# Weight stream of a decoder layer: every second transfer issued by GpSimd instead of SyncE

## The chip, the cores and the metric

The program runs on the 8 cores of one Trainium2 chip, the same program on each core with its own data; there is no traffic between the cores. The metric is the device time in microseconds of the slowest core. A core has TensorE (PE), VectorE (DVE), ScalarE (ACT), GpSimd (POOL) and SyncE (SP), which wait for each other by semaphores, and 16 DMA engines, which copy between HBM and SBUF what the other engines issue.

## The reference

One decoder layer on 256 tokens of width 2048, float32: a mixer with two attentions side by side, cross-attention into 256 memory tokens, and a mixer that retrieves single-neuron experts. Each is followed by a layer norm over `ALPHA * x + sublayer(x)`.

```python
def hybrid_mixer(x, w_in, ...):
    proj = x @ w_in
    y_nsa = nsa_attention(proj[..., :OFF_NSA_KV], ...) @ w_branch_nsa
    y_mla = mla_attention(proj[..., OFF_MLA_Q:OFF_MLA_KV], ...) @ w_branch_mla
    mg = jax.nn.sigmoid(proj[..., OFF_MERGE:]).reshape(B, T, N_BRANCHES, D)
    return (mg[:, :, 0] * y_nsa + mg[:, :, 1] * y_mla) @ w_mix_out

def memory_attention(x, mem, w_q, w_k, w_v, w_o):
    ...
    p = jax.nn.softmax(jnp.einsum('bthd,bmhd->bhtm', q, k).astype(jnp.float32), axis=-1)
    o = jnp.einsum('bhtm,bmhd->bthd', p.astype(v.dtype), v).reshape(B, T, MEM_HEADS * MEM_HEAD_DIM)
    return o @ w_o

def peer_ffn(x, w_query, sub_keys, expert_u, expert_v):
    ...
    experts = e1 * PEER_N_KEYS + e2          # 16 of 16384 for each token and each of 8 heads
    act = jax.nn.gelu(jnp.einsum('chkd,cd->chk', expert_u[e_c], x_c))
    return jnp.einsum('chk,chkd->cd', g_c * act, expert_v[e_c])
```

## The kernel before

Each core computes 32 of the 256 tokens. What attention needs of all tokens (keys and values, the compressed keys, the latent) every core computes for itself, so every core reads every weight once: `STREAM` lists 185 units of 128 x 2048 float32 (1 MiB), in the order in which TensorE uses them. After the stream come 64 gathers (`GATHERED`): for four pairs of heads, 8 of expert rows `u` and 8 of expert rows `v`, each 128 rows of 8 KB (1 MiB), picked by indices that VectorE has computed for the pair (`choose`, semaphore `chosen`).

The stages, by units: `small` (0: rotary key and gates), `cmp`, `ks`, `vs` (keys and values, each a heavy product over all 256 tokens, woven with light units q, w1 of the own tokens), r0, r1 (37 to 44), `ckv` (45 to 54) with n0, n1, then n2, n3, the latent attention (`uk`, `uv`) with the gate units a and b, `mk` and nb, `mv` and mb, mix0 to mix3 (143 to 158), the first norm, mv/mq (159 to 164), memory attention, mo (165 to 168), the second norm, pq (169 to 184), then per pair the choice and the gathers. VectorE makes the dot products of the `u` rows (L1290), TensorE the weighted sums of the `v` rows with diagonal matrices (L865).

A planner (`slots_of_units`) gives each unit one of 18 slots of SBUF: a ring of 10 and 8 more that are open only while their tensors are not alive. Where two neighbouring slots are free it makes one transfer of two units (`WIDTH[u] == 2`, 2 MiB, rows of 16 KB for each partition), otherwise one of 1 MiB with rows of 8 KB. That makes 102 transfers. `FREE_AFTER[u]` is the unit whose use frees the slot, negative at the start. In the opening the transfers of units 0, 1, 2, 4, 6, 8, 10 and 12 wait for nothing; unit 13 waits for unit 1, unit 15 for unit 3.

SyncE issues, in order, x_all (L457), x_own (L458), the transfer of unit 0, five constants (L472), and then all the stream's transfers, each behind the wait for its slot (L469; the memory tokens at L463 in between). It waits on `used`, which TensorE raises after the last matmul of each unit. TensorE waits on `unit_in[slot]` for the landing (`landed`), a count of 16 for each transfer into that slot, and uses the units strictly in the order of the stream.

GpSimd clears two tiles, waits for the bias row (L1324), writes it to HBM, reads it back in four windows (L1328), waits for the rotated queries (`rope_ready`) and a transpose, loads five late constants (L1333), and then issues the gathers (L1340), each behind `chosen` of its pair and the wait for its slot, on the semaphores `rows_in[slot]`.

Of the kernel before, what the change touches and what calls it, by code (L numbers as in the profile page):

```python
# [26 lines left out]
P = 128  # L27
D = 2048
KD = D // P
T = 256  # L30
# [136 lines left out]
SLOT, FREE_AFTER, WIDTH = slots_of_units()  # L167


def issue_of(unit):  # L170
    return unit if unit in WIDTH else unit - 1


def landings(unit):

    first = issue_of(unit)
    return SLOT[first], sum(SLOT[u] == SLOT[first] for u in WIDTH if u <= first)


def bucket_rows(core):  # L180
# [47 lines left out]
def layer_kernel(nc, a, out):  # L228
    ctx = ExitStack()
    with ctx:  # L230
# [188 lines left out]
        def place(unit):  # L419

            return slots[SLOT[unit]]

        def wait_slot_free(eng, unit):

            last = FREE_AFTER[unit]
            if last < 0:
                return
            by_dve = 0 if last < WEIGHT_UNITS else dots_before(last)
            if last >= WEIGHT_UNITS and GATHERED[last - WEIGHT_UNITS][1] == "u":
                eng.wait_ge(dotted, by_dve)  # L430
            else:
                eng.wait_ge(used, last + 1 - by_dve)

        def gather_landed(eng, gather):

            unit = GATHER_UNIT[gather]
            before = SLOT[WEIGHT_UNITS:unit].count(SLOT[unit])
            eng.wait_ge(rows_in[SLOT[unit]], 16 * (before + 1))
            return place(unit)

# [13 lines left out]
        @block.sync  # L454
        def _(sp):

            sp.dma_start(x_all[:, :, :], a["x_all"]).then_inc(x_in, 16)  # L457
            sp.dma_start(x_own[:, :, :], a["x_own"]).then_inc(own_in, 16)  # L458
            for u in range(WEIGHT_UNITS):
                if u == MEM_FROM:  # L460

                    sp.wait_ge(used, max(n for n in range(u) if SLOT[n] in SLOT_MEM) + 1)
                    sp.dma_start(mem_t[:, :, :], a["mem_t"]).then_inc(mem_in, 16)  # L463
                if u in WIDTH:
                    wait_slot_free(sp, u)
                if u not in WIDTH:
                    continue
                rows = a["stream"][u * P * UNIT:(u + WIDTH[u]) * P * UNIT].rearrange("(p c) -> p c", p=P)
                sp.dma_start(wide[SLOT[u]] if WIDTH[u] == 2 else place(u), rows).then_inc(unit_in[SLOT[u]], 16)  # L469
                if u == 0:  # L470
                    for dst, src in const_loads:
                        sp.dma_start(dst, src).then_inc(const_in, 16)  # L472
            sp.wait_ge(normed, 1)
            sp.dma_start(out, res3[:, :]).then_inc(stored, 16)
            sp.wait_ge(stored, 16)

        @block.tensor
        def _(pe):
            def landed(name, m=0):

                unit = UNIT_AT[name, m]
                slot, count = landings(unit)
                pe.wait_ge(unit_in[slot], 16 * count)
                return place(unit)

            def wait_empty(b, stage):
# [832 lines left out]
        def _(pool):  # L1319
            pool.memset(flat[:, :, :, :], 0.0).then_inc(cleared, 1)  # L1320
            pool.memset(ones[:, :], 1.0).then_inc(cleared, 1)

            wait_taken(pool, "att0", "bias")
            pool.dma_start(bias_rows, bias_row[:, :]).then_inc(bias_out, 16)  # L1324
            pool.wait_ge(bias_out, 16)
            for h in range(GRP):
                window = bass.AP(bias_rows.tensor, h * ROW, [[1, TOK], [GRP * ROW, STEPS], [1, T]])
                pool.dma_start(bias[h * TOK:(h + 1) * TOK, :, :], window).then_inc(bias_in, 16)  # L1328

            pool.wait_ge(rope_ready, 1)  # L1330
            wait_taken(pool, "att1", "kpet")
            for dst, src in late_loads:
                pool.dma_start(dst, src).then_inc(late_in, 16)  # L1333
            for gather in GATHERED:
                pair, table, j = gather
                unit = GATHER_UNIT[gather]
# [95 lines left out]
```

## Time and profile before

| | us |
|---|---|
| median of 3 runs (lowest, highest) | 807.68 (807.16, 808.68) |
| the profiled execution | 806.66 |
| its span, slowest core | 804.9 |
| its spans over the cores | 802.9 to 804.9 |

| engine | busy us | share |
|---|---|---|
| PE | 520.5 | 65% |
| PEld | 236.5 | 29% |
| DVE | 201.2 | 25% |
| POOL | 88.3 | 11% |
| ACT | 56.9 | 7% |

HBM is read at 332 GB/s over the span (266.88 MB). An execution's time is a little more than its longest span. Times within the trace are in us from the start of the span of the slowest core; L469 is a line of the kernel before. A DMA has three times in the trace: the issue on the issuing engine, the packets on the 16 DMA engines, and the landing, when its semaphore is full. PE is TensorE's matmuls, PEld its weight loads, which overlap them.

### The profile page before, as it was taken

Reading aid. Unit: us, or ns where it says so; the run is one execution under the profiler, and the core shown is the slowest. Engines: PE = TensorE matmul, PEld = TensorE weight load, DVE = VectorE, ACT = ScalarE, POOL = GpSimd, SP = SyncE. Lnnn points to the kernel's source line nnn. Section 1 sums busy time; section 2 is a strip of 40 time slices with the busy share of each in tenths; the row PEclk is TensorE's granted clock in tenths of the full one; section 3 lists DMA queues with packets and bytes.
Section 4 is the critical chain, followed back from the end, with each engine's and each line's share of the span. In section 5 each row is a group of like instructions: output and inputs, shape, how many; then the busy total and the mean of one; then the engine's idle time right before and its main releaser. Section 6 shows DMA issues by size and latency. Waiting matters only on the chain.

```text
span 804.9 us, 7333 instructions; the slowest of 8 cores (802.9 to 804.9 us)
## 1 busy us (share of the span) xinstructions
PE 520.5 (65%) x3160; PEld 236.5 (29%) x3160; DVE 201.2 (25%) x471; ACT 56.9 (7%) x138; POOL 88.3 (11%) x80
## 2 busy tenths in 40 slices
PE   1999999789786764679778464586844132406134
PEld 1876753333342321247422011132322000000000
DVE  0101000221231110100000001044559854170531
ACT  0000000210321100000000000011212000000000
POOL 1010000001000000000000000000051777223000
PEclk9999999899998887899969766698857575555555
DMA  8999999999999999999999999999999999999993
GB/s 267 334 331 323 336 345 343 342 340 342 324 350 335 347 341 347 342 344 341 343 340 346 342 344 338 346 341 344 340 333 329 341 346 338 341 333 342 344 338 116
DMA packets 26208, 267.64 MB, mean 333 GB/s; under 512 B 3622, under 2 KB 4107, under 8 KB 4672
## 3 DMA queue, kind: packets, MB, share of 16 engines
q1 hardware_dynamic: 15984, 199.15, 72.6%
q0 software_dynamic: 9616, 67.85, 24.8%
q8 instruction: 25, 0.41, 0.2%
q10 hardware_dynamic: 576, 0.18, 0.1%
q14 instruction: 7, 0.06, 0.0%
HBM read 266.88 MB, written 0.28 MB: 332 GB/s over the span
## 4 chain that ended last, share of the span: by engine, by line
DMA 50%; PE 35%; DVE 10%; ACT 2%; issue 1%; another core or an unknown queue 1%; POOL 0%; SPq 0%; POOLq 0%; DVEq 0%; ACTq 0%
DMA t_ring<-stream 19%; DMA t_ring<-peer_v,t_experts 17%; DMA t_ring_x<-stream 14%; PE big L563 9%; PE big L576 9%; PE acc L528 8%; PE big L701 2%; PE big L865 1%; DVE t_ring L1290 1%; PE acc L550 1%; PE fold L517 1%; PE big L624 1%; PE att L595 1%; ACT t_probs L901 1%
## 5 line engine op out<-in xcount | busy, mean ns | idle before, releaser
L865 PE MATMUL big<-t_ring,t_diag 128*32 128x512 f32 x160 | 35.3, 986 | 118.0 <-DVE t_diag L1298 79.6
L528 PE MATMUL acc<-t_ring,t_x_own 128*32 128x512 f32 x424 | 60.8, 665 | 26.6 <-DMA t_ring<-stream 26.6
L1340 POOL DMA_INDIRECT t_ring<-peer_u,t_experts x20 | 29.1, 1457 | 429.9 <-DVE t_experts L1272 397.9
L1022 DVE STREAM_TRANSPOSE t_partial<-acc 128x512 f32<-128x512 f32 (+1 forms) x37 | 25.9, 699 | 198.3 <-PE acc L528 177.7
L1290 DVE CUSTOM_DVE_ANT_0 t_ring<-t_ring,t_x_rep 128x2048 f32<-128x2048 f32 x20 | 45.7, 2291 | 66.4 <-DMA t_ring<-peer_u,t_experts 66.4
L563 PE MATMUL big<-t_x_all,t_ring 128*128 128x256 f32 x224 | 52.7, 396 | 0.0
L865 PEld LDWEIGHTS big<-t_ring,t_diag 128*32 128x32 f32 x160 | 4.6, 137 | 147.0 <-DVE t_diag L1298 82.3
L563 PEld LDWEIGHTS big<-t_x_all,t_ring 128*128 128x128 f32 x224 | 43.8, 198 | 9.8 <-issue 3.7
L576 PE MATMUL big<-t_ring,t_x_all 128*128 128x512 f32 x96 | 42.8, 599 | 0.0
L528 PE MATMUL acc<-t_ring,t_y_sum 128*32 128x512 f32 x96 | 19.5, 949 | 20.3 <-DMA t_ring<-stream 20.3
L528 PE MATMUL acc<-t_ring,t_o_mla 128*32 128x512 f32 x104 | 18.1, 825 | 12.4 <-DMA t_ring<-stream 12.4
L576 PEld LDWEIGHTS big<-t_ring,t_x_all 128*128 128x128 f32 x96 | 17.7, 190 | 25.1 <-issue 25.1
L528 PEld LDWEIGHTS acc<-t_ring,t_x_own 128*32 128x32 f32 x424 | 10.7, 113 | 46.7 <-issue 30.6
L701 PE MATMUL big<-t_ring,t_x_all 128*128 128x64 f32 x64 | 13.9, 422 | 16.2 <-DMA t_ring<-stream 16.2
L1340 POOL DMA_INDIRECT t_ring<-peer_v,t_experts x20 | 20.7, 1035 | 25.3 <-PE big L865 20.6
L576 PE MATMUL big<-t_ring,t_mem_t 128*128 128x512 f32 x48 | 22.6, 626 | 1.0 <-DMA t_ring<-stream 1.0
L563 PE MATMUL big<-t_mem_t,t_ring 128*128 128x256 f32 x96 | 22.2, 391 | 0.7 <-DMA t_ring<-stream 0.7
L563 PEld LDWEIGHTS big<-t_mem_t,t_ring 128*128 128x128 f32 x96 | 18.7, 198 | 5.0 <-DMA t_ring<-stream 1.6
L517 PE MATMUL fold<-t_partial,t_fold_m 128*32 128x128 f32 (+1 forms) x296 | 17.4, 307 | 4.0 <-DVE t_partial L1022 4.0
L1290 DVE CUSTOM_DVE_ANT_0 t_ring_x<-t_ring_x,t_x_rep 128x2048 f32<-128x2048 f32 x8 | 18.3, 2291 | 4.0 <-DMA t_ring_x<-peer_u,t_experts 4.0
L517 PEld LDWEIGHTS fold<-t_partial,t_fold_m 128*32 128x32 f32 x296 | 9.2, 120 | 34.0 <-issue 17.8
L528 PE MATMUL acc<-t_ring,t_o_nsa 128*32 128x512 f32 x104 | 14.3, 669 | 6.7 <-DMA t_ring<-stream 6.7
(289 smaller groups left out, 579.5 us busy)
## 6 DMA issues: line engine op xcount, KB each, us to landing
t_ring<-stream SPq DMA_DIRECT2D x67, 2048.0 KB, 33.0
t_ring_x<-stream SPq DMA_DIRECT2D x9, 2048.0 KB, 34.0
t_ring_mem<-stream SPq DMA_DIRECT2D x7, 2048.0 KB, 31.1
t_ring_out<-stream SPq DMA_DIRECT2D x6, 1024.0 KB, 40.9
t_ring<-stream SPq DMA_DIRECT2D x5, 1024.0 KB, 22.1
t_ring_mid<-stream SPq DMA_DIRECT2D x4, 1024.0 KB, 29.0
t_ring_flat<-stream SPq DMA_DIRECT2D x4, 1024.0 KB, 31.6
t_x_all<-x_all SPq DMA_DIRECT2D x1, 2048.0 KB, 10.7
```

The lines of the kernel that those rows point to most:

```text
L517: mm = pe.matmul(dst[i * TOK:(i + 1) * TOK, 0:blocks * TOK], fold_m[:, :], turned[:, :, i, :], start=True, stop=True)
L528: mm = pe.matmul(acc[lit(name) % 2][j * TOK:(j + 1) * TOK, :], tokens[:, GRP * m + j, :], w[:, j * 512:(j + 1) * 512], start=m == 0, stop= ...
L550: mm = pe.matmul(acc[lit(name) % 2][j * TOK:(j + 1) * TOK, 0:CMP_HID], flat[:, kv, pos, :], w[:, i * CMP_HID:(i + 1) * CMP_HID], start=pos ...
L563: mm = pe.matmul(big[b // 2][:, b % 2 * T:(b % 2 + 1) * T], w[:, j * 512 + b * P:j * 512 + (b + 1) * P], x[:, k, :], start=k == 0 and b % ...
L576: mm = pe.matmul(big[t][:, :], x[:, k, t * P:(t + 1) * P], w[:, j * 512:(j + 1) * 512], start=k == 0, stop=k == KD - 1)
L595: mm = pe.transpose(dst[:, b * P:(b + 1) * P], src[:, b * P:(b + 1) * P], ident[:, :])
L624: pe.matmul(big[1][:, 0:P], v, probs_t[:, (2 * b + t) * P:(2 * b + t + 1) * P], start=b == 0 and t == 0, stop=False)
L701: mm = pe.matmul(big[0][:, t * ROPE:(t + 1) * ROPE], x_all[:, k, t * P:(t + 1) * P], w[:, k * P:k * P + ROPE], start=k == 0, stop=k == KD - 1)
L865: mm = pe.matmul(big[1][q * TOK:(q + 1) * TOK, :], diag[:, pair % 2, j, :], rows[:, q * 512:(q + 1) * 512], start=pair + j == 0, stop=pair ...
L1022: dve.transpose(partial[:, n % 2, 0:cols], acc[n % 2][:, 0:cols]).then_inc(acc_taken[n % 2], 1)
L1290: dve.tensor_tensor_reduce(rows, rows, x2_rep[:, :], 1.0, 0.0, ALU.mult, ALU.add, dots[:, pair, j:j + 1]).then_inc(dotted, 1)
L1340: pool.indirect_dma_start(place(unit), None, a["peer_" + table], bass.IndirectOffsetOnAxis(ap=experts[:, pair, j:j + 1], axis=0)).then_inc ...
```

## The change

The stream's 102 transfers are numbered in order; of those from the fourth on every second is issued by GpSimd (`BY_POOL`: units 4, 8, 12, 15, 19, 23, ...), the others by SyncE as before. There are 50 of the one and 52 of the other. Slots, widths, waits for slots and TensorE's order stay. A transfer of GpSimd's counts on `rows_in[slot]`, which the gathers use later, so `landings` counts for each engine by itself and `gather_landed` adds the stream's landings of the slot.

In GpSimd's program the bias round trip stands ahead of its first stream transfer that waits for a slot (unit 15), and the late loads ahead of its first one whose slot is freed by a unit behind the last `ckv` unit (unit 67). The gathers stand behind all of them.

```diff
--- before.py
+++ after.py
@@ -167,6 +167,10 @@
 SLOT, FREE_AFTER, WIDTH = slots_of_units()
 
 
+ISSUES = sorted(u for u in WIDTH if u < WEIGHT_UNITS)
+BY_POOL = ISSUES[3::2]
+
+
 def issue_of(unit):
     return unit if unit in WIDTH else unit - 1
 
@@ -174,7 +178,8 @@
 def landings(unit):
 
     first = issue_of(unit)
-    return SLOT[first], sum(SLOT[u] == SLOT[first] for u in WIDTH if u <= first)
+    by_pool = first in BY_POOL
+    return by_pool, SLOT[first], sum(SLOT[u] == SLOT[first] for u in ISSUES if u <= first and (u in BY_POOL) == by_pool)
 
 
 def bucket_rows(core):
@@ -431,10 +436,15 @@
             else:
                 eng.wait_ge(used, last + 1 - by_dve)
 
+        def load_of(u):
+
+            rows = a["stream"][u * P * UNIT:(u + WIDTH[u]) * P * UNIT].rearrange("(p c) -> p c", p=P)
+            return wide[SLOT[u]] if WIDTH[u] == 2 else place(u), rows
+
         def gather_landed(eng, gather):
 
             unit = GATHER_UNIT[gather]
-            before = SLOT[WEIGHT_UNITS:unit].count(SLOT[unit])
+            before = SLOT[WEIGHT_UNITS:unit].count(SLOT[unit]) + sum(SLOT[u] == SLOT[unit] for u in BY_POOL)
             eng.wait_ge(rows_in[SLOT[unit]], 16 * (before + 1))
             return place(unit)
 
@@ -461,12 +471,10 @@
 
                     sp.wait_ge(used, max(n for n in range(u) if SLOT[n] in SLOT_MEM) + 1)
                     sp.dma_start(mem_t[:, :, :], a["mem_t"]).then_inc(mem_in, 16)
-                if u in WIDTH:
-                    wait_slot_free(sp, u)
-                if u not in WIDTH:
+                if u not in WIDTH or u in BY_POOL:
                     continue
-                rows = a["stream"][u * P * UNIT:(u + WIDTH[u]) * P * UNIT].rearrange("(p c) -> p c", p=P)
-                sp.dma_start(wide[SLOT[u]] if WIDTH[u] == 2 else place(u), rows).then_inc(unit_in[SLOT[u]], 16)
+                wait_slot_free(sp, u)
+                sp.dma_start(*load_of(u)).then_inc(unit_in[SLOT[u]], 16)
                 if u == 0:
                     for dst, src in const_loads:
                         sp.dma_start(dst, src).then_inc(const_in, 16)
@@ -479,8 +487,8 @@
             def landed(name, m=0):
 
                 unit = UNIT_AT[name, m]
-                slot, count = landings(unit)
-                pe.wait_ge(unit_in[slot], 16 * count)
+                by_pool, slot, count = landings(unit)
+                pe.wait_ge((rows_in if by_pool else unit_in)[slot], 16 * count)
                 return place(unit)
 
             def wait_empty(b, stage):
@@ -1320,17 +1328,24 @@
             pool.memset(flat[:, :, :, :], 0.0).then_inc(cleared, 1)
             pool.memset(ones[:, :], 1.0).then_inc(cleared, 1)
 
-            wait_taken(pool, "att0", "bias")
-            pool.dma_start(bias_rows, bias_row[:, :]).then_inc(bias_out, 16)
-            pool.wait_ge(bias_out, 16)
-            for h in range(GRP):
-                window = bass.AP(bias_rows.tensor, h * ROW, [[1, TOK], [GRP * ROW, STEPS], [1, T]])
-                pool.dma_start(bias[h * TOK:(h + 1) * TOK, :, :], window).then_inc(bias_in, 16)
-
-            pool.wait_ge(rope_ready, 1)
-            wait_taken(pool, "att1", "kpet")
-            for dst, src in late_loads:
-                pool.dma_start(dst, src).then_inc(late_in, 16)
+            after_bias = min(u for u in BY_POOL if FREE_AFTER[u] >= 0)
+            after_late = min(u for u in BY_POOL if FREE_AFTER[u] > LAST["ckv"])
+            for u in BY_POOL:
+                if u == after_bias:
+                    wait_taken(pool, "att0", "bias")
+                    pool.dma_start(bias_rows, bias_row[:, :]).then_inc(bias_out, 16)
+                    pool.wait_ge(bias_out, 16)
+                    for h in range(GRP):
+                        window = bass.AP(bias_rows.tensor, h * ROW, [[1, TOK], [GRP * ROW, STEPS], [1, T]])
+                        pool.dma_start(bias[h * TOK:(h + 1) * TOK, :, :], window).then_inc(bias_in, 16)
+                if u == after_late:
+                    pool.wait_ge(rope_ready, 1)
+                    wait_taken(pool, "att1", "kpet")
+                    for dst, src in late_loads:
+                        pool.dma_start(dst, src).then_inc(late_in, 16)
+                if FREE_AFTER[u] >= 0:
+                    pool.wait_ge(used, FREE_AFTER[u] + 1)
+                pool.dma_start(*load_of(u)).then_inc(rows_in[SLOT[u]], 16)
             for gather in GATHERED:
                 pair, table, j = gather
                 unit = GATHER_UNIT[gather]
```

## Rows read from the trace of the kernel before

**Rows 1.** The page's slices: 40 equal parts of the span, DMA busy tenths and GB/s.

```profile
DMA  8999999999999999999999999999999999999993
GB/s 267 334 331 323 336 345 343 342 340 342 324 350 335 347 341 347 342 344 341 343 340 346 342 344 338 346 341 344 340 333 329 341 346 338 341 333 342 344 338 116
```

**Rows 2.** The page's DMA queues: packets, MB, share of 16 engines.

```profile
q1 hardware_dynamic: 15984, 199.15, 72.6%
q0 software_dynamic: 9616, 67.85, 24.8%
```

**Rows 3.** Stretches: length, busy us and count per engine, clock, DMA share, GB/s.

```profile
2.00:16.00 14.00, 0.00 (x0) 0.00 (x0) 0.43 (x1) 1.28 (x1) 0.69 (x2) 1.00 0.91 278
16.00:240.00 224.00, 209.26 (x1182) 122.03 (x1183) 31.14 (x106) 23.29 (x63) 5.67 (x10) 0.97 1.00 339
240.00:560.00 320.00, 221.90 (x1361) 88.52 (x1359) 45.27 (x105) 17.88 (x41) 0.00 (x0) 0.82 1.00 343
...
586.00:602.00 16.00, 10.23 (x96) 4.23 (x96) 14.92 (x64) 1.67 (x5) 12.21 (x13) 0.79 0.97 336
604.00:620.00 16.00, 7.67 (x68) 4.82 (x60) 11.06 (x47) 5.66 (x12) 0.94 (x1) 0.62 0.99 331
620.00:780.00 160.00, 42.70 (x208) 5.85 (x208) 76.67 (x81) 2.12 (x5) 52.17 (x48) 0.54 0.99 340
```

**Rows 4.** TensorE's waits, 16 to 240 and 244 to 524 us: total, times, longest.

```profile
PE big L701 <- DMA t_ring<-stream: 16.5, 1, 16.5
...
PE acc L528 <- DMA t_ring<-stream: 63.3, 20, 8.2
```

**Rows 5.** Line L469, the stream's issues: ns min/median/max, first and last start; landing.

```profile
L469 SPq DMA_DIRECT2D t_ring<-stream x72: 327/328/1963, 1.7 to 555.8; - x72
...
DMA to landing us min/median/max: 14.8/32.1/47.7
```

**Rows 6.** Timeline of SyncE, 0 to 60 us: start, us, what, count.

```profile
6.42 6.81 SPq L469 DMA_DIRECT2D t_ring<-stream  x5
...
42.22 10.31 SPq L469 DMA_DIRECT2D t_ring<-stream  x3
```

**Rows 7.** Timeline of GpSimd, 0 to 60 us.

```profile
2.49 0.21 POOL L1321 MEMSET t_ones<- 128x128 f32 x1
...
40.35 2.26 POOL L1328 DMA_DIRECT2D t_bias<-bias_rows  x4 [6.58 <-DMA bias_rows<-t_bias_row]
```

**Rows 8.** Timeline of GpSimd, 540 to 600 us: the first gather.

```profile
584.62 1.02 POOL L1340 DMA_INDIRECT t_ring<-peer_u,t_experts  x1 [397.94 <-PE acc L528]
```

**Rows 9.** Line L1340, the gathers' issues from 622 to 636 us.

```profile
L1340 POOL DMA_INDIRECT t_ring<-peer_u,t_experts x3: 1905/1912/2242, 622.7 to 629.7; - x3
```

**Rows 10.** Timeline of SyncE, 548 to 556 us, and two landings of L469 (issues 552.17, 554.29).

```profile
552.17 0.33 SPq L469 DMA_DIRECT2D t_ring_out<-stream  x1
554.29 1.79 SPq L469 DMA_DIRECT2D t_ring<-stream  x2
...
DMA to landing us min/median/max: 36.5/36.5/36.5
...
DMA to landing us min/median/max: 43.8/43.8/43.8
```

**Rows 11.** Line L469, one issue at a time: at 81.9 and at 89.9 us.

```profile
L469 SPq DMA_DIRECT2D t_ring<-stream x1: 328/328/328, 81.9 to 81.9; - x1
DMA to landing us min/median/max: 24.2/24.2/24.2
...
L469 SPq DMA_DIRECT2D t_ring<-stream x1: 328/328/328, 89.9 to 89.9; - x1
```

**Rows 12.** Timeline of TensorE, 515 to 572 us: the last mix units.

```profile
517.51 3.64 PE L528 MATMUL acc<-t_ring,t_y_sum 128*32 128x512 f32 x16 [4.81 <-DMA t_ring<-stream]
```

**Rows 13.** DMA queue of GpSimd, 41 to 56 and 620 to 780 us: packets, MB, share.

```profile
q0 software_dynamic: 192, 0.52, 13.0%
...
q0 software_dynamic: 7459, 54.32, 98.8%
```

## The prediction

> **What bounds the kernel now.** I read the slices of the page first: the DMA row stands at 9 in nearly every slice and the rate at 320 to 350 GB/s from the second to the last but one [rows 1]. Then the queues: SyncE's hardware queue carries 199 MB, GpSimd's software queue 68 MB, nearly all of it the gathers at the end [rows 2]. The reader is to see a kernel that is a pipe of 267.6 MB: whatever keeps the 16 DMA engines busy leaves the time alone, whatever lets them run dry or move fewer bytes per us adds to it one for one, down to the few us at both ends.
>
> The table by stretch says at what rate the pipe runs [rows 3]: 278 GB/s in the first 14 us, 339 to 240 us, 343 with SyncE's queue alone to 560 us, 336 in the 16 us in which both queues have work, 331 just after, and 340 in the gathers with GpSimd's queue alone. Next, who waits for whom. Up to 240 us TensorE waits for data once, 16.5 us for the first unit, then not again; later it waits for stream units again and again (20 waits, 63 us on the largest line) [rows 4]. So in the first part TensorE frees the slots and sets when transfers are issued, later the transfers set TensorE's pace. An issue costs SyncE 0.33 us in the median and its data land 32 us later: the next transfers are already queued in the DMA rings, so the issuing engine limits nothing [rows 5].
>
> **The change part by part.** Of the 102 stream transfers 50 move to GpSimd (91 of the 185 units, 49% of the bytes); both queues keep the order of the units, and each waits only for its own slots.
>
> *Issue time.* SyncE loses 50 issues of 0.33 us and, in the opening, of up to 1.4 us (five take 6.8 us) [rows 5, 6]. None stood on the path, since x_all and unit 0 fill the ring meanwhile. Removed: 0. GpSimd gains 50 issues. Its four direct loads take 2.26 us, a gather 1.02 us with VectorE at small operations, 1.91 us under the dot products [rows 7 to 9]. One issue is wanted per two transfers, every 12.2 us (4 MiB at 343 GB/s). Bounds 0.57 to 1.9 us each, hidden by the transfers already queued: 0. Without that cover it would be 50 x 1.9 = 95 us at most.
>
> The row shows a GpSimd issue nearly twice as long while VectorE multiplies from SBUF [rows 9]. The Trainium skill, page "SBUF — State Buffer", box 'The "DVE blocks DMA" trap (SWDGE)' in its section on the two sides of SBUF, says that a DMA issued from GpSimd has its descriptors written by GpSimd, which is locked out while VectorE holds the shared port. By that rule all 50 issues could be late by one VectorE operation; the trace agrees with the doubled gather issues, and the sum is still 0, as VectorE's operations in the stream are short.
>
> *Things in GpSimd's program order.* The stream issues now stand before, between and behind its other DMAs. Units 4, 8 and 12 go out first, at about 2.7 us, after the memsets; then the bias round trip, whose four loads end at 42.6 us, and only then unit 15, which needs unit 3 used, that is the time of the issues from 42.2 us on [rows 6, 7]. If the bias came later than the slot, unit 15 would wait and TensorE behind it; but both hang on TensorE's same first work, so they shift together: 0, at worst 2 us of a backlog. The late loads wait for the rotated queries, made from the r units (37 to 44); unit 67, behind the late loads, waits for unit 55 to be used, which TensorE takes after those. Cost 0. The gathers stand behind the last stream issue, which is long out when the first is chosen at 584.6 us [rows 8]. Cost 0 to issue; in the ring they now queue behind GpSimd's last stream units, while TensorE gets those sooner.
>
> *The opening.* Today SyncE's ring holds x_all (2 MiB), x_own (0.25) and unit 0 (1) ahead of TensorE's start at 16.5 us [rows 4]. Now GpSimd's ring offers 5 MiB beside them. How two rings share is seen at 588.6 us: a 2 MiB transfer of 16 KB rows lands 9.5 us after its predecessor (554.29 + 43.8 against 552.17 + 36.5) where 343 GB/s alone makes 6.1, beside gathers of 8 KB rows [rows 3, 10]. That is one packet in turn: eight of SyncE's, eight half as large of GpSimd's, 6.1 + 3.1 = 9.2 us. Here SyncE's three transfers have 8 packets for each engine, GpSimd's three too, so nearly all 8.25 MiB (8.65 MB) pass before unit 0 is in: 2 + 25 us at 343 GB/s, 2 + 31 at 278 [rows 3], less some 1.5 us for GpSimd's later start. TensorE starts at 26 to 31.5 instead of 16.5, 9.5 to 15 us late; I take 11.5. This is no loss yet: the bytes moved are needed anyway. It takes from the backlog. I took the time from each issue after 30 us to the last landing ahead of it; it is smallest at 89.9 us: the transfer issued at 81.9 lands at 106.1, so 16.2 us of work are queued [rows 11]. After the change 4.7 us are left (1.2 to 6.7). The pipe does not run dry: 0 in the sum, and 0 to 3 us in the range.
>
> *Order of landing.* Two alternate transfers share the pipe, so the first of the two lands up to 6.1 us later than today and the second when it did. From 240 us TensorE waits for landings, so it loses up to 6.1 us of its lead, and the backlog of some 32 us (the median time to landing) [rows 5] falls to 26: 0.
>
> *The handover to the gathers.* The last mix unit is waited for until 517.5 us [rows 12]; from there a chain of two norms, memory attention and the first choice ends in the first gather at 584.6 [rows 8]. Without gathers the stream would end 3 MiB after 588.6 us, at 597.8. So the choice has 13.2 us to spare; a mix unit 6.1 us late leaves 7. Cost 0.
>
> *The rate.* GpSimd's queue alone moves 340 GB/s, SyncE's 343 [rows 3], 0.9% less. GpSimd's share of the stream's 194 MB takes 278 us: 2.5 us if its stream transfers are as the gathers, and as their rows are twice as long and in order I take half, 1.25 us. Bounds: nothing, and 336 against 343 for the whole stream of 566 us, 11.6 us; the 331 just after, with one queue alone, speaks against laying that dip to two queues. On the other side the opening has a hole: (343 - 278) x 14 us is 0.9 MB or 2.7 us, which a second ring could fill. Part of it is small loads that stay; I take 0.5 of 0 to 2.7.
>
> *Sum.* The profiled execution took 806.66 us (span 804.9 and 1.8 around it). 806.66 + 1.25 - 0.5 = 807.4. The median of the runs shown is 1.0 above that execution, so 807.68 + 0.75 = 808.4.
>
> **The rivals.** *The opening's hole is filled*, and the rate stays: 807.7 - 2.3 = 805.4. For it: the first slice at 267 GB/s [rows 1]. Against: the ring is not empty there, the packets are small. 0.15.
>
> *Two rings cost rate throughout.* Half of the bound of 11.6: 807.7 + 5.8 = 813.5, and with the opening's 0.5 gained 813. For: 336 in the mixed stretch [rows 3]. Against: 331 without mixing. 0.18.
>
> *The pipe runs dry in the first 200 us.* One mechanism: TensorE's late start eats the backlog of 16.2 us at 89.9 us. It decides once the start plus what a fresh transfer needs to get going passes 16.2 us; at 15 + some 3 to start it is 2 to 3 us short, and every us short is one lost: 811. For: the upper end of the opening. Against: as TensorE is later, no unit keeps it waiting. 0.13.
>
> *GpSimd's rows are cut small.* Its 1 KB bias rows travel gathered into 4 KB packets (0.52 MB in 192 packets, 64 of them the completions of four loads), its 8 KB gather rows whole (54.32 MB in 7459, completions among them, 7.3 KB in the mean) [rows 13]. If 16 KB rows went as 4 KB, SyncE's would take 4 of 5 parts, and GpSimd's units would come late by as much of SyncE's queue as overtakes them, up to 25 us of the 32. TensorE would start sooner (at some 21 us), but the mix units would miss the 13.2 us of the handover: a gap of 25 - 13 = 12 us, 819. Against: a row above 4 KB has gone whole. 0.07. The Trainium skill, page "DMA: Bandwidth & Descriptors", section "SWDGE vs HWDGE vs iDMA", gives a packet as preferably at most 4096 B and calls it the point at which an engine changes rings. By that rule the time would be the 819 of this rival; the 8 KB gather packets do not agree with a hard limit.
>
> That the change moves nothing, since both queues feed the same engines, is the forecast's own case with its small terms gone: 807.7.
>
> **How the numbers follow.** Forecast 0.47 at 808.4, the others 0.15, 0.18, 0.13, 0.07. The measurement tells 0.2% (1.6 us) from no change. The forecast's case gives 0.02 to faster, 0.39 to same, 0.06 to slower; the fast rival 0.13 and 0.02; the mixed rate 0.16 slower and 0.02 same; the dry pipe 0.11 and 0.02; small packets all slower. Faster 0.15, same 0.45, slower 0.40. The range of 804.8 to 814 leaves out the small packets and the outer ends of the others.
>
> **What would show it.** Right: 805 to 815 us at work in the DMA row without a slice below 8; TensorE's first wait at 26 to 31 us instead of 16.5; a rate near 342 GB/s from 240 to 560 us; hardware and software queue at 104 and 163 MB; the first gather chosen before 595 us. A lower rate there is the mixed rate; a dip between 60 and 200 us is the dry pipe; a dip at 600 us the handover; more packets on the software queue the cut rows. What would make it wrong most of all is a landing order that is worse than one transfer.

## The result, and the profile after

| | before | after |
|---|---|---|
| median (lowest, highest), us | 807.67 (805.9, 809.0) | 812.12 (809.3, 840.1) |
| ratio of the times, 95% interval | | 1.0053 (1.0040 to 1.0066) |
| the profiled execution, us | 806.66 | 810.96 |
| its spans over the cores, us | 802.9 to 804.9 | 802.8 to 809.1 |
| mean of these spans, us | 803.9 | 805.6 |

The change makes the kernel 0.5% slower, some 4 us. The mean core lost 1.7 us in the profiled execution, the slowest one 4.2: what is lost differs from core to core, and the slowest sets the time. In some executions of every kernel, the one before too, one pair of cores ends some eight us or more behind the rest; medians called undisturbed are without these, while the ratios of the experiments leave out only the worst of them, are uncertain by some 0.4% or more, and say little of middle_only, open_one_again and late_only, where most executions of before were of this kind. The undisturbed median of before is 807.4 (mean core 804.0); that of after is 811.0 (806.4). The page of after, core 4, with slices of 20 us and the queues (compare [rows 1, 2]):

```profile
DMA  8979999999999999999999999999989999999994
GB/s 270 338 246 344 334 331 342 345 336 347 344 336 336 347 342 347 335 346 346 339 346 343 340 344 337 346 340 339 341 282 322 345 342 343 325 341 344 347 335 177
...
q0 software_dynamic: 16816, 163.27, 59.3%
q1 hardware_dynamic: 8784, 103.73, 37.5%
```

Bytes have moved from one queue to the other as the diff says, and the packets of all queues are 26207 together (26208 before), so no row was cut smaller. There are two holes: 246 GB/s from 40 to 60 us and 282 from 587 to 607. Everywhere else the pipe runs nearly as before. The table by stretch, core 4 (columns as in [rows 3]):

```profile
2.00:16.00 14.00, 0.00 (x0) 0.00 (x0) 0.00 (x0) 1.28 (x1) 2.43 (x5) 1.00 0.92 287
16.00:240.00 224.00, 195.23 (x1108) 114.98 (x1109) 29.89 (x104) 21.53 (x59) 14.94 (x28) 0.99 0.98 330
240.00:560.00 320.00, 216.53 (x1350) 90.03 (x1351) 41.00 (x95) 17.46 (x42) 13.73 (x26) 0.83 1.00 342
620.00:780.00 160.00, 41.15 (x200) 6.01 (x200) 85.00 (x112) 3.71 (x8) 64.91 (x48) 0.53 0.99 340
```

With both queues in the stream from 240 to 560 us the rate is 342 against 343 GB/s. What went missing went missing at the two ends of the stream.

**The hole of the opening.** TensorE's waits, SyncE's timeline from 0 to 60 us (start, us, what, count) and the landings of its last two early issues, after, core 4:

```profile
PE big L709 <- DMA t_ring<-stream: 30.5, 1, 30.5
```

```profile
5.48 19.21 SPq L477 DMA_DIRECT2D t_ring<-stream  x3
24.73 3.43 SPq L477 DMA_DIRECT2D t_ring_mem<-stream  x1
55.83 0.33 SPq L477 DMA_DIRECT2D t_ring<-stream  x1
```

```profile
L477 SPq DMA_DIRECT2D t_ring<-stream x1: 9614/9614/9614, 15.1 to 15.1; - x1
L477 SPq DMA_DIRECT2D t_ring_mem<-stream x1: 3432/3432/3432, 24.7 to 24.7; - x1
...
DMA to landing us min/median/max: 32.9/34.5/36.0
```

TensorE gets unit 0 at 30.5 us, 14.0 later than in [rows 4] (29.2 to 30.8 over the cores). So it frees the first slot later, and SyncE issues its next transfer at 55.8 instead of 42.2 [rows 6] (41.7 before on this same core 4). The last transfer queued by then lands at 24.7 + 32.9 = 57.6 us: 1.8 us of work are left at the moment of that issue. Before, core 4, the last early issue and its landing:

```profile
L469 SPq DMA_DIRECT2D t_ring_mid<-stream x1: 600/600/600, 14.0 to 14.0; - x1
...
DMA to landing us min/median/max: 45.1/45.1/45.1
```

It landed at 59.1, so 17.5 us of work were left at 41.7 (16.9 on the core of [rows 6]). The DMA row of the same 60 us in slices of 1.5 us, first before, then after, core 4:

```profile
DMA  0799699999999999999998999899998799999999
```

```profile
DMA  0799899999898999989899999999999999631099
GB/s 0 197 438 275 249 250 278 270 350 333 267 267 285 389 276 342 381 317 362 292 323 379 373 351 322 328 328 317 328 382 306 339 339 371 239 156 66 33 98 197
```

From 51 us the engines run out one after another (6, 3, 1, 0 tenths), well ahead of the last landing: in the packets of the trace one engine alone works from 55.8 us on, with rows of 16 KB one behind the other, 0.61 us each. The next data come at 57. From 20 to 60 us core 4 moves 11.6 MB instead of 13.4, the mean of the cores 12.4: 1.0 MB, or 2.9 us at 342 GB/s, are missing. Not all of it is in the time: the mean core is 1.7 us later in this execution and 2.4 in the undisturbed ones. Part comes back in the tail, where the pipe was not full before: the page's last slice moves 177 GB/s instead of 116 [rows 1].

**The hole of the handover.** Single issues of the two queues and their landings. First core 4 of after, GpSimd (L1348, unit 159) and SyncE (L477, unit 161), then the same two on core 6:

```profile
L1348 POOL DMA_DIRECT2D t_ring_x<-stream x1: 527/527/527, 497.9 to 497.9; - x1
DMA to landing us min/median/max: 38.9/38.9/38.9
...
L477 SPq DMA_DIRECT2D t_ring<-stream x1: 328/328/328, 499.9 to 499.9; - x1
DMA to landing us min/median/max: 37.1/37.1/37.1
```

```profile
L1348 POOL DMA_DIRECT2D t_ring_x<-stream x1: 527/527/527, 486.6 to 486.6; - x1
DMA to landing us min/median/max: 38.9/38.9/38.9
...
L477 SPq DMA_DIRECT2D t_ring<-stream x1: 327/327/327, 491.8 to 491.8; - x1
DMA to landing us min/median/max: 39.6/39.6/39.6
```

On core 6 the two land in turn, at 525.5 and 531.4. On core 4 they land together, at 536.8 and 537.0, as do the two before (524.2, 524.4) and those after (545.7, 545.8). The first of such a pair is late by up to a whole transfer, and the slots that it frees, and so the next issues, are late with it. In the kernel before unit 159 landed at 523.2 on core 4, so it is 13.6 us late here. Of that, an estimated 5.6 us are bytes that core 4 is behind (187.7 MB moved by 560 us, 189.6 before), which shifts the end of the stream as well; the other 8 us are laid to the order. On core 6 it is 1.6 us late (523.9 before), with as many bytes moved by 560 us as before.

The trace also shows where core 4 falls into step. Unit 64 of GpSimd and the next one of SyncE still land 1.0 us apart, at 230.4 and 231.4. Then come GpSimd's five late loads; behind them unit 67 lands 12.1 us later than SyncE's unit 69 and together with its unit 73, and so it goes on to the end of the stream. As an example GpSimd's unit 71 and SyncE's unit 77, at 263.5 and 263.6:

```profile
L1348 POOL DMA_DIRECT2D t_ring<-stream x1: 532/532/532, 222.9 to 222.9; - x1
...
DMA to landing us min/median/max: 40.6/40.6/40.6
...
L477 SPq DMA_DIRECT2D t_ring<-stream x1: 328/328/328, 241.7 to 241.7; - x1
...
DMA to landing us min/median/max: 21.9/21.9/21.9
```

The first gathers, timeline of GpSimd, after, core 4 and core 6:

```profile
597.54 1.01 POOL L1355 DMA_INDIRECT t_ring<-peer_u,t_experts  x1 [28.08 <-DVE t_experts L1280]
```

```profile
585.64 1.01 POOL L1355 DMA_INDIRECT t_ring<-peer_u,t_experts  x1 [26.64 <-DVE t_experts L1280]
```

Core 4's is 12.9 us later than [rows 8]. The DMA row of core 4, 560 to 620 us in slices of 1.5, shows the gap:

```profile
DMA  9999999989999999999999863289999999999999
GB/s 333 399 322 339 328 360 328 328 339 371 317 360 339 350 344 322 339 333 328 350 322 350 295 246 158 93 175 404 366 311 289 284 311 306 322 295 322 344 366 333
```

From 593 us the engines run out one after another again, some 9 us ahead of the stream's last landing at 602.8, and the gathers come too late to fill in. Core 4 moves 19.1 MB in these 60 us instead of the 20.2 of the mean core before, which is 3.2 us. On the other cores the first gather comes at 585.6 to 591.4, and nothing is missing. So every core is short of bytes in the opening (by 0.3 to 1.8 MB), and a core whose late units land late enough is short once more.

### The profile page after: what moved, and what is told of

Same layout as the page of the kernel before. It is cut to its first block, busy times and chain, and to the rows that moved or that the text cites. A ratio compares the mean times of both kernels' runs of the same rounds, so it can differ in the third digit from the quotient of the medians.

```text
span 809.1 us, 7333 instructions; the slowest of 8 cores (802.8 to 809.1 us)
## 1 busy us (share of the span) xinstructions
PE 507.9 (63%) x3160; PEld 232.7 (29%) x3160; DVE 201.3 (25%) x471; ACT 56.9 (7%) x138; POOL 114.2 (14%) x130
## 2 busy tenths in 40 slices
DMA packets 26207, 267.64 MB, mean 331 GB/s; under 512 B 3622, under 2 KB 4107, under 8 KB 4672
## 3 DMA queue, kind: packets, MB, share of 16 engines
q0 software_dynamic: 16816, 163.27, 59.3%
## 4 chain that ended last, share of the span: by engine, by line
DMA 56%; PE 32%; DVE 9%; issue 2%; ACT 1%; POOL 0%; SPq 0%; POOLq 0%; DVEq 0%
DMA t_ring<-stream 29%; DMA t_ring<-peer_v,t_experts 17%; DMA t_ring_x<-stream 10%; PE big L584 9%; PE big L571 7%; PE acc L536 7%; PE big L709 2%; PE big L873 2%; DVE t_ring L1298 1%; PE acc L558 1%; PE fold L525 1%; DVE t_ring_x L1298 1%; PE att L655 0%; DVE t_pick L1273 0%; DVE t_pick L1269 0%
## 5 line engine op out<-in xcount | busy, mean ns | idle before, releaser
L536 PE MATMUL acc<-t_ring,t_x_own 128*32 128x512 f32 x424 | 61.1, 669 | 28.7 <-DMA t_ring<-stream 28.7
L1348 POOL DMA_DIRECT2D t_ring<-stream x37 | 19.8, 536 | 381.5 <-PE acc L536 240.5
L709 PE MATMUL big<-t_ring,t_x_all 128*128 128x64 f32 x64 | 13.9, 422 | 30.5 <-DMA t_ring<-stream 30.5
L536 PE MATMUL acc<-t_ring,t_o_mla 128*32 128x512 f32 x104 | 20.2, 902 | 15.4 <-DMA t_ring<-stream 15.4
L584 PEld LDWEIGHTS big<-t_ring,t_x_all 128*128 128x128 f32 x96 | 17.7, 190 | 25.1 <-issue 25.1
L536 PE MATMUL acc<-t_ring,t_y_sum 128*32 128x512 f32 x96 | 15.1, 758 | 12.9 <-DMA t_ring<-stream 12.0
L709 PEld LDWEIGHTS big<-t_ring,t_x_all 128*128 128x128 f32 x64 | 13.7, 332 | 30.5 <-DMA t_ring<-stream 30.5
L571 PEld LDWEIGHTS big<-t_mem_t,t_ring 128*128 128x128 f32 x96 | 19.1, 201 | 5.6 <-DMA t_ring<-stream 1.8
```

The source lines that it names most:

```text
L536: mm = pe.matmul(acc[lit(name) % 2][j * TOK:(j + 1) * TOK, :], tokens[:, GRP * m + j, :], w[:, j * 512:(j + 1) * 512], start=m == 0, stop= ...
L571: mm = pe.matmul(big[b // 2][:, b % 2 * T:(b % 2 + 1) * T], w[:, j * 512 + b * P:j * 512 + (b + 1) * P], x[:, k, :], start=k == 0 and b % ...
L584: mm = pe.matmul(big[t][:, :], x[:, k, t * P:(t + 1) * P], w[:, j * 512:(j + 1) * 512], start=k == 0, stop=k == KD - 1)
L709: mm = pe.matmul(big[0][:, t * ROPE:(t + 1) * ROPE], x_all[:, k, t * P:(t + 1) * P], w[:, k * P:k * P + ROPE], start=k == 0, stop=k == KD - 1)
L1348: pool.dma_start(*load_of(u)).then_inc(rows_in[SLOT[u]], 16)
```

## The experiments

Each diff is against the changed kernel. All of them compute the whole output. By the ratios only late_only is told to be slower than before. What follows rests on the traces, on the undisturbed medians and on the mean cores. The mean core takes 806.2 to 806.4 us where GpSimd's three transfers share the opening (after, only_open, late_on_sync) and 804.2 to 804.6 where they are SyncE's or only one is GpSimd's (open_on_sync, middle_only, open_one_again, all_on_pool). In open_waits, where the opening is whole and the handover late on seven cores, it takes 805.9.

**open_on_sync: the opening as it was**

```diff
-BY_POOL = ISSUES[3::2]
+BY_POOL = [u for u in ISSUES[3::2] if FREE_AFTER[u] >= 0]
```

> The changed kernel with units 4, 8 and 12 given back to SyncE; 47 transfers stay with GpSimd. If the loss comes from the opening (TensorE starts 14 us late and the pipe runs dry between 40 and 60 us), TensorE's first wait is 16.5 us again, the stretch from 20 to 60 us moves 335 GB/s on every core instead of 291 to 325, and the time is that of before within 0.2% (ratio 0.998 to 1.002). If two queues cost something all along the stream, the ratio stays at 1.005. If the handover to the gathers is at fault, it stays at 1.003 or more and the stretch from 580 to 600 us still dips on one core.

Ratio 0.9982 (0.9945 to 1.0019); undisturbed 808.0 (11 executions, 806.2 to 811.4), mean core 804.2. TensorE starts at 14.4 to 17.9 us, and 20 to 60 us moves 13.4 MB as before. Three transfers taken back from GpSimd (units 4, 8 and 12) return 3.0 of the 3.6 us. One core still shows the other hole, though its landings are not in step: GpSimd's and SyncE's next stand 3 to 4 us apart there, and unit 159 lands 8.4 us later than before, at 531.7 (issue at 491.7 instead of 484.0). Landing together is thus not the only way to be late. Table by stretch, core 7 (first gather at 593.3 us, 18.5 MB):

```profile
560.00:620.00 60.00, 38.46 (x388) 17.00 (x384) 38.23 (x136) 7.31 (x17) 16.34 (x18) 0.79 0.92 308
```

**only_open: nothing but the opening**

```diff
-BY_POOL = ISSUES[3::2]
+BY_POOL = [u for u in ISSUES[3::2] if FREE_AFTER[u] < 0]
...
             for u in BY_POOL:
-                ...
                 pool.dma_start(*load_of(u)).then_inc(rows_in[SLOT[u]], 16)
+            wait_taken(pool, "att0", "bias")
+            ...
+                pool.dma_start(dst, src).then_inc(late_in, 16)
```

> The other half alone: GpSimd issues units 4, 8 and 12 and no other stream transfer. If the opening is the cause, TensorE starts at 30 us, 20 to 60 us moves some 310 GB/s, and the ratio is 1.003 to 1.006. If two queues along the stream or the handover are the cause, the ratio is 1.000 to 1.002, although TensorE starts late.

Ratio 1.0015 (0.9977 to 1.0054); undisturbed 810.5 (8 executions, 808.8 to 812.7), mean core 806.2. The three early transfers alone make 3.1 of the 3.6 us. The DMA row of core 4, 0 to 60 us in slices of 1.5, has the same hole as after:

```profile
DMA  0679899998989989999999999999989899862037
```

Its first gathers come at 583.7 to 586.5 us on the six undisturbed cores, and there is no second hole.

**late_on_sync: the last 42 units as they were**

```diff
-BY_POOL = ISSUES[3::2]
+BY_POOL = [u for u in ISSUES[3::2] if u < 143]
```

> The changed kernel with every transfer from unit 143 (mix0) on given back to SyncE; opening and middle as in the changed kernel. If the opening is the whole cause, the ratio stays at 1.004 to 1.006. If the handover takes part, by the late landing of the mix units on some cores, the first gather comes at 584 to 588 us plus what the start lost on every core, no core dips at 580 to 600 us, and the ratio falls to 1.002 to 1.004. If both queues cost throughout, it falls by a fifth of the loss, to 1.004.

Ratio 1.0009 (0.9966 to 1.0051); undisturbed 810.3 (6 executions, 809.9 to 810.5), mean core 806.4. The first gathers come at 582.2 to 589.1 us and no core is short of bytes there; table by stretch, core 7:

```profile
20.00:60.00 40.00, 30.85 (x170) 26.02 (x171) 2.63 (x10) 0.39 (x2) 3.30 (x6) 1.00 0.97 322
560.00:620.00 60.00, 35.26 (x360) 17.99 (x360) 38.35 (x148) 10.25 (x24) 15.43 (x16) 0.74 0.99 334
```

The opening's loss stays in the mean core; only the spread of the cores shrinks, from 6.4 to 4.6 us in the mean. The handover was worth some 0.7 us of the slowest core's time, less than an interval here can settle, though its gap is gone from the trace.

**open_waits: GpSimd's first transfers wait for unit 0**

```diff
+                if u == BY_POOL[0]:
+                    pool.wait_ge(unit_in[SLOT[0]], 16)
                 if FREE_AFTER[u] >= 0:
                     pool.wait_ge(used, FREE_AFTER[u] + 1)
```

> The changed kernel, all 50 transfers with GpSimd, but GpSimd waits for the landing of unit 0 before its first one. The same three transfers on the same queue, only later: if it is the sharing of the pipe ahead of unit 0, and not the queue, that costs, TensorE starts at 16 to 17 us and the ratio is 0.998 to 1.002. If GpSimd's queue is worse for the opening in itself, or the rest of the stream costs, it stays above 1.003.

Ratio 1.0001 (0.9944 to 1.0057); undisturbed 810.0 (6 executions, 808.0 to 813.2), mean core 805.9. The first half held: TensorE starts at 14.8 to 17.7 us, and 20 to 60 us moves 13.5 MB. The time did not come back, against what I expected; the ratio alone would hide this. The first gathers are late on seven of eight cores (589.9 to 595.2 us, one at 585.6), and 560 to 620 us moves 19.0 MB in the mean, 1.2 less than before: 3.5 us. GpSimd's first gather and the DMA row, 560 to 620 us, core 7:

```profile
594.87 1.01 POOL L1357 DMA_INDIRECT t_ring<-peer_u,t_experts  x1 [28.08 <-DVE t_experts L1280]
```

```profile
DMA  9999999999989999999631200799799999999999
GB/s 350 355 328 328 371 328 350 328 328 333 366 295 350 344 322 306 382 355 300 213 164 76 87 33 27 229 388 289 186 289 279 311 344 300 360 328 311 328 360 360
```

So the two holes are separate, and how the second falls hangs on how the two queues stand to each other. Here two cores are in step long before the late loads: on core 1 unit 34 of GpSimd and unit 36 of SyncE land 0.2 us apart, at 138.0 and 138.1, and so do the pairs behind them to the end. The step alone does not foretell the loss: on core 2 the pairs also land together, unit 159 at 525.2, and the first gather is in time at 585.6. Why the opening puts nearly all cores late here was not tried.

**middle_only: GpSimd only from unit 15 to 142**

```diff
-BY_POOL = ISSUES[3::2]
+BY_POOL = [u for u in ISSUES[3::2] if FREE_AFTER[u] >= 0 and u < 143]
```

> The changed kernel with both ends given back to SyncE: units 4, 8, 12 of the opening and all from unit 143 (mix0) on. The middle of the stream, two thirds of it, still alternates. If opening and handover together are the whole loss, the ratio is that of before within 0.1% and the spread of the cores is that of before (some 4 us), 20 to 60 us moves 13.4 MB and 560 to 620 us moves 20.2 MB on every core. If alternating costs anything by itself, in rate or in order, the ratio is 1.002 or more.

Undisturbed 808.9 (11 executions, 806.9 to 811.8) beside 807.4 for before, mean core 804.6 beside 803.9. (Ratio 0.9952, 0.9912 to 0.9992.) Neither hole is there; table by stretch, core 0:

```profile
20.00:60.00 40.00, 40.00 (x239) 30.70 (x239) 2.92 (x10) 0.67 (x3) 4.09 (x7) 1.00 1.00 338
560.00:620.00 60.00, 37.97 (x358) 19.36 (x358) 40.97 (x160) 11.50 (x27) 15.11 (x16) 0.70 0.99 337
```

The two ends explain all but 0.7 us of the 2.4 that the mean core lost; of the slowest core's 3.6 us 1.5 stay, where I had expected 0.8 or less, so the two ends are not shown to be all. The bytes show where it goes in the profiled execution: 60 to 240 us moves 60.8 MB (61.1 before), 240 to 560 moves 109.3 (109.6), about 1 us in each, spread along the stream. In after itself both stretches move what before moves, to 0.1 MB, so this is no fixed price of two queues; its cause stays open.

**open_one and open_one_again: only units 4 and those from 15 on by GpSimd**

```diff
-BY_POOL = ISSUES[3::2]
+BY_POOL = [u for u in ISSUES[3::2] if u not in (8, 12)]
```

> The changed kernel with only unit 4 (2 MiB) of the opening on GpSimd, units 8 and 12 on SyncE. By turns of packets, only x_all then shares the pipe: TensorE starts 2 MiB later than before less the head start, at 21 to 22.5 us instead of 16.5 and 30. That is 5 to 6 us out of a backlog of 16.9 us, so 20 to 60 us moves 13.2 MB or more and no loss comes from the opening; the time then has the handover alone, ratio 0.999 to 1.003 like the kernel with the opening on SyncE. If the loss grew in step with the lateness of TensorE instead of setting in once the backlog is gone, 40% of the 3 us would be seen: 13.0 MB.

> The kernel with only unit 4 of the opening on GpSimd once more, for its time: the first series had one undisturbed run. TensorE starts at 22 to 23 us on an undisturbed core and 20 to 60 us moves 13.2 MB. With the backlog theory the opening costs 0.6 us or less and the time is that of the kernel with the whole opening on SyncE, 0.999 to 1.002 of before. If lateness itself costs, in step with it, half of the opening's 3 us is seen: 1.002 to 1.004.

The first series had a single undisturbed execution (808.4); the second 11, with a median of 808.1 (806.1 to 809.1), mean core 804.5, beside 808.5 (5 executions) and 804.4 for before on the same chip. (Ratio 0.9939, 0.9904 to 0.9974.) TensorE starts at 22.2 to 23.7 us, 6 to 7 late. GpSimd's ring holds 3 MiB less beside unit 0 than in after, and the DMA row has no hole. 20 to 60 us moves 13.1 MB, between the 13.2 of the backlog theory and the 13.0 of a loss in step with the lateness, so this number does not decide; what does is that the next stretch makes it up. The table by stretch, core 4:

```profile
20.00:60.00 40.00, 37.69 (x209) 30.58 (x210) 2.92 (x10) 0.39 (x2) 3.32 (x6) 1.00 1.01 328
60.00:240.00 180.00, 164.32 (x958) 87.66 (x956) 28.22 (x96) 22.90 (x61) 12.16 (x23) 0.99 1.00 341
```

Over the cores 20 to 240 us moves 74.5 MB, as before, where after moves 73.3. So the late start does not cost in step with its length: half the delay costs nothing that these series can tell, 14 us cost 3. The backlog takes it until it is used up. Core 4 still shows the other hole (first gather at 592.7 us, 18.8 MB).

**all_on_pool: from unit 13 on every transfer by GpSimd**

```diff
-BY_POOL = ISSUES[3::2]
+BY_POOL = [u for u in ISSUES if FREE_AFTER[u] >= 0]
```

> Every stream transfer that waits for a slot (94 of 102) issued by GpSimd, the opening by SyncE. One ring again, but the software one. If the software queue moves stream rows as slowly as gathers (340 GB/s against 343), 240 to 560 us moves 108.8 MB instead of 109.6 and the ratio is 1.004 to 1.006. If the queue makes no difference to the rate, 109.4 to 109.7 MB, units land 6 us apart again, the first gather comes at 584 to 586 us, and the ratio is 1.000 to 1.002.

Ratio 0.9995 (0.9938 to 1.0052); undisturbed 807.7 (6 executions, 806.2 to 808.2) beside 807.4, mean core 804.2, spread 2.9 us. The whole stream by GpSimd's queue costs nothing; first gathers at 583.3 to 586.9 us. Page's queues and the stretch, core 0:

```profile
q0 software_dynamic: 23152, 248.21, 90.2%
```

```profile
240.00:560.00 320.00, 222.08 (x1342) 87.65 (x1338) 42.88 (x99) 17.88 (x41) 29.57 (x55) 0.80 1.00 341
```

So it is neither the issuing engine nor the kind of queue: what is left is that there are two, and their order against each other.

**loads_later: the late loads ahead of unit 110 instead of 67**

```diff
-            after_late = min(u for u in BY_POOL if FREE_AFTER[u] > LAST["ckv"])
+            after_late = min(u for u in BY_POOL if FREE_AFTER[u] > LAST["uk3"])
```

> The changed kernel with GpSimd's five late loads moved from ahead of unit 67 to ahead of unit 110. In the changed kernel unit 67 lands 15 to 20 us after unit 66, SyncE's unit 69 only 7 us after it. If that is the late loads' small packets, each of which takes a whole turn against a 16 KB packet of SyncE, unit 67 now lands at most 10 us after unit 66, within 3 us of unit 69, and a gap of some 15 us appears at unit 110. If it is something else in GpSimd's queue, unit 67 stays 15 us or more behind. The time says little: single run.

A single execution, whose time tells nothing of the change; it is read on core 4, one of the undisturbed. The issue of unit 67 by GpSimd and its landing, first after, then this kernel:

```profile
L1348 POOL DMA_DIRECT2D t_ring<-stream x1: 544/544/544, 218.2 to 218.2; - x1
DMA to landing us min/median/max: 32.8/32.8/32.8
```

```profile
L1348 POOL DMA_DIRECT2D t_ring<-stream x1: 530/530/530, 222.0 to 222.0; - x1
DMA to landing us min/median/max: 17.4/17.4/17.4
```

In after unit 67 lands at 251.0, 19.5 us after unit 66 and 12 behind SyncE's unit 69. Here it lands at 239.3, 8.2 after unit 66 and 4.5 ahead of unit 69 (243.8). The delay has gone with the loads: units 106 and 110 of the same queue stand 21.9 us apart instead of 12.1, so 9.8 us, where about 15 were expected. Five small loads in front of a transfer, 186 KB together, push it back by some 10 us. They also move the two queues against each other: on core 4 unit 104 of SyncE lands 15.0 us behind unit 102 of GpSimd, unit 112 only 1.2 us behind unit 110. No run leaves the loads out of GpSimd's queue with a time that could be compared, so what they cost by way of the order stays open.

**late_only: GpSimd only from unit 143 on**

```diff
-BY_POOL = ISSUES[3::2]
+BY_POOL = [u for u in ISSUES[3::2] if u >= 143]
```

(The bias round trip and the late loads stand ahead of the loop, as in the kernel before.)

> Only the last part alternates: the transfers from unit 143 (mix0) on whose place is GpSimd's stay with it, everything before is SyncE's. If the order of landing at the end delays the first choice by itself, the transfer of unit 159 lands 10 to 13 us after that of unit 157 (6 us before), the first gather comes at 587 to 593 us instead of 584.4, those cores where it comes after some 590 us lose 1 MB or more between 560 and 620 us, and the slowest core's time is 1 to 3 us above before while 20 to 60 us stays at 13.4 MB. If the handover only suffers because the opening or the middle came late, the first gather stays at 584 to 586 us and the ratio is 1.000.

Ratio 1.0104 (1.0037 to 1.0172); median of all six executions 820.2 (814.6 to 822.8), mean core 812.1, 8 us above before: the slowest of all, where I had expected 1 to 3 us on the slowest core. The opening is untouched (13.4 MB), the first gathers come at 596.8 to 606.0 us, and 560 to 620 us moves 15.8 to 19.3 MB. DMA issues of core 4 from 440 to 470 us (count, KB each, us to landing), and the DMA row of core 1 from 560 to 620:

```profile
t_ring<-stream SPq DMA_DIRECT2D x3, 2048.0 KB, 53.1
t_ring_x<-stream POOLq DMA_DIRECT2D x1, 2048.0 KB, 15.6
t_ring<-stream POOLq DMA_DIRECT2D x1, 2048.0 KB, 17.9
```

```profile
DMA  9999999989899989998996100000079999989999
GB/s 339 317 360 339 240 317 350 339 317 339 328 371 339 350 306 328 371 306 295 350 366 251 66 27 22 11 0 0 0 98 371 333 328 284 306 240 328 328 284 322
```

A ring that starts empty beside a full one is served in turn with it, so its first transfers overtake all that is queued in the other: 15.6 us from issue to landing against 53.1, which is longer than any landing before [rows 5]. I had expected unit 159 to land 10 to 13 us after unit 157; it landed 12 to 19 us before it (seven cores), and unit 157 itself 13 to 22 us later than before. The order was the other way round, so this run shows that an order of landing alone can cost time, not that after's did: TensorE needs the units in order, and the data that it has early it can't use.

## Why the prediction was right and wrong

The time lies in the range (812.1, or 811.0 undisturbed, in 804.8 to 814.0), but the likeliest case, 808.4 and no change to be measured, is not what happened. The range held because it was drawn wide enough for rivals, not by the mechanism of the forecast. By the steps:

- *Issue time, 0*: right. GpSimd's issues take 0.53 us in the stream, SyncE's 0.33, and all_on_pool loses nothing with 94 of them on GpSimd. What I did not foresee is that SyncE's own early issues take up to 9.6 us (8.8, 9.6 and 3.4) while the rings are filled; TensorE does not wait for them.
- *GpSimd's program order, 0*: the bias was no trouble. For the late loads I looked at whether their wait holds unit 67 up (it doesn't), not at their time in the ring, some 10 us. In bytes the backlog there covered it: from 60 to 240 us after moves 61.0 MB in the mean of the cores, before 61.1. In order it did not: on core 4 the two queues land together from there on.
- *One packet in turn*: right, and so was the start it gave, 26 to 31.5 us: measured 29.2 to 30.8, 14.0 late on core 4, near the upper bound where I took 11.5. The Trainium skill, page "DMA: Bandwidth & Descriptors", section "Queues, rings and completion order", says that a DMA engine takes turns between the queue rows that hold work, packet by packet. The trace agrees: 30.5 us instead of 16.5 for unit 0, the late loads' 10 us, and 15.6 us for a transfer that enters an empty ring.
- *"The pipe does not run dry: 0 in the sum"*: this is the step that failed, and it is most of the loss (bytes worth 2.9 us in the mean of the cores; open_on_sync gets back 3.0 of the 3.6 us, only_open makes 3.1). The backlog itself was not far off: 16.2 us at 89.9, where the first issue that waits for TensorE has 16.9 to 17.5 at 42. Three things were: the delay was 14.0 us and not 11.5, so 1.8 us were left on core 4 and not 4.7; the rival counts some 3 us for a fresh transfer to get going, and the sum does not; and a backlog told by the last landing is too long, as the engines ran out from 51 us on, 6 us ahead of it. The rival *the pipe runs dry*, with a chance of 0.13, is the mechanism that came true, at 51 to 57 us and not from 60 to 200. That its 811 met the measured time is in part luck: by its own rule a delay of 14.0 us costs 14.0 + 3 - 16.2 = 0.8 us, and 2.9 us' worth of bytes was missing, while the measured time also holds the handover, which the rival leaves out.
- *Order of landing, up to 6.1 us late, and the handover, 0*: wrong on some cores. I allowed a mix unit 6.1 us and took 7 of the 13.2 us as left. On core 4 the order made unit 159 some 8 us late, by which 5 should have been left; but the 13.2 us were again counted to the last landing, and the engines ran out some 9 us ahead of it. So the room was some 4 us by this estimate, and 8 do not fit. In the time this is small: late_on_sync, without the gap, is 0.7 us faster than after, which no interval here settles. I also took alternate landings for granted; core 4 landed them together. In its own words the prediction named the danger, a landing order worse than one transfer.
- *The rate, +1.25, bound 11.6*: not there. 342 against 343 GB/s from 240 to 560 us with both queues, 109.4 against 109.6 MB with GpSimd's alone. middle_only moved 109.3. The rival of the mixed rate is out.
- *The opening's hole, -0.5*: not there either, from 0 to 20 us both kernels move 5.4 MB. The second ring adds work to a pipe that is already full. The rival at 805.4 is out.
- *Rows cut small*: out, with 26207 packets instead of 26208 and 163.27 MB in 16816 on the software queue.
- *What would show it*: start, rate and queues came as told; the first gather was before 595 us on seven cores, not on the slowest; and a slice of the DMA row below 8, the third with 7, showed the forecast wrong.

Open stays why cores differ in how their two queues stand to each other, what beside landing together makes unit 159 late, and 0.7 us of the mean core (1.5 of the slowest) in middle_only. No variant was measured faster than the kernel before in undisturbed executions. That fits its trace: its pipe was full, and the issuing engine was not what it waited for.

## What to carry to other kernels

Two queues on a full pipe are not more bandwidth. They are a different order, and where a consumer takes data in order, that order is what you pay for: put nothing on the second queue that is needed later than what is still queued on the first. For a late start, look at the first issue that hangs on the consumer, and count the backlog there, less what the engines lose by running out unevenly. A delay below it was free here (6 to 7 us), one above it was not (14 us cost some 3). On several cores read the slowest one too: here the mean core lost 1.7 us and the time 4.3.

## What the runs showed of the hardware

- GpSimd's queue carried direct loads of 2 MiB in rows of 16 KB as fast as SyncE's, on all eight cores at once: 109.4 and 109.6 MB in 320 us.
- An empty ring beside a full one does not queue behind it: 15.6 and 17.9 us from issue to landing, where the full one took 53.1.
- Small transfers count by packets, not by bytes: five small loads, 186 KB together, which is 0.6 us at 342 GB/s, held up the transfer behind them by 9.8 us.
- The 16 engines do not finish together: at the end of a backlog the last one worked from 55.8 to 57.4 us by itself, and the busy share had fallen from 51 us on.
- SyncE's issue of one 2 MiB transfer took 9.6 us at 15.1 us of the span, against 0.33 in the stream, with several transfers queued on both sides.
- The two queues' landings fell into step, two together every 12 us, on core 4, and came 4 to 8 us apart on core 6 in the same execution.
